# The chunks of a unit take turns inside the contraction loop, in the projection and the first gates

## The chip, the core and the metric

The kernel runs on one core of a Trainium2 chip. The core has five engines that work in parallel, each on its own list of instructions in order: TensorE (PE, matmuls), VectorE (DVE), ScalarE (ACT), GpSimd (POOL) and SyncE (SP, which here issues loads). They wait for each other through semaphores. The metric is the time of one execution on the device in microseconds; smaller is better.

## The reference

Two residual layers over 2048 prompt frames and 64 sample frames with 1024 channels, all in float32. Layer 1 is a convolution module, layer 2 a spatial gating unit.

```python
# layer 1: h = rmsnorm(x)
a, g, z = split(h @ w_in)                  # 1024 -> 3 x 1024
c = a * sigmoid(g)
y = causal_depthwise_conv31(c)             # + 30 rows of history
x = x + rmsnorm((silu(layernorm(y)) * silu(z)) @ w_out)
# layer 2: h = rmsnorm(x)
u, v = split(gelu(h @ w_uv)); z = h @ w_z  # 1024 -> 3 x 2048
v = layernorm(v)
s = u * (W_s[group] @ v + b[group]) * silu(z)   # W_s 128 x 128 per 256 channels
x = x + rmsnorm(s @ w_out)
```

Outputs are x for both sets of frames, the last 30 rows of c, and the normalised v of the sample frames.

## The kernel before

Every large product is made of three matmuls on rounded parts: a float32 operand is split into a high part (a copy to a rounded type, made by ACT) and a low part (the remainder, made by DVE), and the product is high x high + high x low + low x high. The helper `three` (L1365) issues them; its first two matmuls have the same stationary block (the first operand) and the third another one.

The 17 tiles of 128 frames are worked in two halves, of 1024 frames (8 tiles) and 1088. A half is cut into chunks of columns, as one bank of PSUM holds 512: two chunks of 512 in the first half, and three of 364, 364 and 360 in the second.

**Projection (layer 1, both halves, PE `a_chunk`, L1381).** A unit n is one block of 128 output channels, in the order g, a, z for each of 8 channel blocks: 24 units in each half, 48 in all. Its stationary blocks are Wh[k] and Wl[k], k = 0 to 7, its moving operands the normalised input HAh and HAl. For a chunk, 24 matmuls (8 values of k, three each) go to one PSUM bank; then the next chunk of the unit meets the same weights. Six banks are used in turn (`a_pos`, `a_free`). A chunk of g is evicted by ACT with a sigmoid to `cs` (L824), a chunk of a by DVE, which multiplies it with cs (L1074), a chunk of z by ACT with silu to `zc` (L829). Weights have three buffers: SP loads `raw` for unit n + 3 when unit n is finished, ACT copies unit n + 2 to Wh (`a_high`), DVE makes Wl of unit n + 2 (`a_low`). ACT's list (L816) has for unit n: evict chunk 0, copy the weights of unit n + 2, evict the other chunks. DVE's list (L1060) has: some taps of the convolution, the Wl of unit n + 2, the product for chunk 0, more taps, and so on. In units 26 to 33 both also convert a piece of the output weights (Woh, Wol). With units 43 to 47 the first output tiles begin on PE: `o_transpose` (L1401) after chunk 0 of units 43 and 44, and so on. A transpose of the second half of a tile waits for the statistics that DVE took of the first half (L1095).

**Taps.** The convolution runs on DVE alone, one pass over a block for each of its 31 taps (L1053), 16 blocks, 496 passes. `tap_plan` (L42) spreads them: 7 in each unit of the projection from unit 6 on (4 from unit 44), 2 or 3 at each tile of the V stage, 3 + 4 + 4 in each round of the first gates, until none is left. The plan puts 280 in the projection, 76 in the V stage and 140 in the gates.

**Then** the output product of layer 1 and the second normalisation (O stage), v of layer 2 (V stage), and the gates (U stage), for the first half; the same for the second half; and last the output product of layer 2.

**Gates (U stage, PE `u_unit`, L1538).** 16 rounds j in each half. A round has unit 2j (channels of u, evicted by ACT with gelu to `gu`), the mixing of v (`u_mixing`, L1567, 8 or 9 small matmuls), and unit 2j + 1 (channels of z, silu to `sz`); in round 0 both units come ahead of the mixing. The units are built as in the projection, with Uh, Ul, HBh and HBl, and in the first half with two chunks and four banks. DVE's round is (L1275):

```python
u_gate(h, j - 1, 1)          # m *= sz, both chunks
fill(("U", j, 0))            # 3 taps
v_norm(h, j)                 # vt, two passes: the mixing waits for it
u_low(n + 2)
u_add_bias(h, j)
fill(("U", j, 1))            # 4 taps
u_mixed(h, j); u_gate(h, j, 0)
u_low(n + 3)                 # waits for u_high(n + 3)
fill(("U", j, 2))            # 4 taps
```

ACT's is, for each unit n: evict chunk 0, `u_high(n + 2)` (L950), evict chunk 1. In rounds 11 to 14 both engines also convert pieces of the next weights. `ahead` (after units 26 to 31) puts transposes of the next half's output tiles between chunks.

The order is all written out by hand; each engine runs its list in the order of the code.

Of the kernel before, what the change touches and what calls it, by code (L numbers as in the profile page):

```python
# [14 lines left out]
KD = D // P  # L15
KB = EB // P
JA = EA // P
NTILES = 17
# [7 lines left out]
CHUNKS = (((0, 512), (512, 512)), ((0, 364), (364, 364), (728, 360)))  # L26
NCH = (2, 3)
UNITS_A = 3 * JA
# [9 lines left out]
def rows(t):  # L38
    return N_SAMPLE if t == NTILES - 1 else P
# [20 lines left out]
def build(nc, x, wa_in, wa_out, wb_v, wb_uz, wb_out, hist, conv_w, chan_par, pre_g, post_g, b_gb, ws_t, s_bias,  # L60
# [14 lines left out]
    with ctx:  # L75
# [16 lines left out]
        def sem(name):  # L92
            return ctx.enter_context(nc.semaphore(name))
# [30 lines left out]
        HAh = [r("HAh0", [P, KD, WIDTH[0]], f32r)]  # L124
        HAl = [r("HAl0", [P, KD, WIDTH[0]], f32r)]
# [10 lines left out]
        HBh, HBl = [], []  # L136
# [36 lines left out]
        Wh, Wl, raw = [], [], []  # L173
# [48 lines left out]
        Uh, Ul, rawu = [], [], []  # L222
# [23 lines left out]
        PS = ctx.enter_context(nc.psum_tensor("PS", [P, 8, 512], fp32))  # L246
# [4 lines left out]
        def kp(ap):  # L251
# [5 lines left out]
        n1_g, n1_sq, n1_eps, n1_r, n1_sc, n1_tr, n1_hi, n1_lo = (sem(f"n1_{n}") for n in  # L257
            ("g", "sq", "eps", "r", "sc", "tr", "hi", "lo"))
        a_raw = [sem(f"a_raw{i}") for i in range(3)]
        a_hi, a_lo, a_mm, a_sig, a_prod, a_zs = (sem(f"a_{n}") for n in ("hi", "lo", "mm", "sig", "prod", "zs"))  # L260
# [22 lines left out]
        u_hi, u_lo, u_mm, u_gel, u_silu, u_mu, u_mz = (sem(f"u_{n}") for n in  # L283
            ("hi", "lo", "mm", "gel", "silu", "mu", "mz"))
# [23 lines left out]
        def y_use(t):  # L308
            return 1 + sum(1 for u in range(t) if y_slot(u) == y_slot(t))

        def y_slot(t):
            return (t - TILES[half_of(t)][0]) % 3
# [7 lines left out]
        a_pos, a_free, count = {}, [], {"sig": 0, "prod": 0, "zs": 0}  # L320
        a_order = [(n, c) for c in range(2) for n in range(3)]
        a_order += [(n, c) for n in range(3, 2 * UNITS_A) for c in range(NCH[n // UNITS_A])]
        for n, c in a_order:
            kind = ("sig", "prod", "zs")[n % 3]
# [8 lines left out]
        a_done = {"sig": a_sig, "prod": a_prod, "zs": a_zs}  # L333
        A_BANKS = 6
# [25 lines left out]
        u_ring = (4, 5)  # L360
        mix_at = (4, 5)
        u_first, u_free, count = [], [], {"gel": 0, "silu": 0}
        for n in range(4 * KB):
            u_first.append(len(u_free))
            kind = ("gel", "silu")[n % 2]
# [4 lines left out]
        u_done = {"gel": u_gel, "silu": u_silu}  # L370
# [4 lines left out]
        def u_bank(h, p):  # L375
            return (p - u_first[2 * KB * h]) % u_ring[h]
# [17 lines left out]
        def half_of(t):  # L394
            return 0 if t < 8 else 1
# [968 lines left out]
        def _(pe):  # L1364
            def three(out, wh, wl, xh, xl, start, stop):  # L1365
                nc.tensor.matmul(out, wh, xh, start=start, stop=False)  # L1366
                nc.tensor.matmul(out, wh, xl, start=False, stop=False)  # L1367
                return nc.tensor.matmul(out, wl, xh, start=False, stop=stop)  # L1368

            def n1_transpose(t):  # L1370
                n = rows(t)
                pe.wait_ge(n1_sc, t + 1)
                if t >= 8 or t >= 2:
                    pe.wait_ge(n1_lo, t if t >= 8 else t - 1)
                b = 4 if t < 8 and t % 2 else 6
                for k in range(KD):
                    last = nc.tensor.transpose(banks(b)[:, k * P:k * P + n], xn[t % 2][0:n, k * P:(k + 1) * P],  # L1377
                                               ident[0:n, 0:n])
                last.then_inc(n1_tr, 1)

            def a_chunk(n, c):  # L1381
                h, s = n // UNITS_A, n % 3
                c0, w = CHUNKS[h][c]
                p = a_pos[n, c]
                if c == 0:
                    pe.wait_ge(a_lo, n + 1)
                if p >= A_BANKS:
                    kind, v = a_free[p - A_BANKS]
                    pe.wait_ge(a_done[kind], v)
                if n == 0:  # L1390
                    pe.wait_ge(n1_lo, 4 * (c + 1))
                if n == UNITS_A and c == 0:
                    pe.wait_ge(n1_lo, NTILES)
                for k in range(KD):
                    last = three(PS[:, p % A_BANKS, 0:w], Wh[s][:, k, :], Wl[s][:, k, :], HAh[h][:, k, c0:c0 + w],
                                 HAl[h][:, k, c0:c0 + w], k == 0, k == KD - 1)
                last.then_inc(a_mm, 1)
                if 0 <= p - 2 < 9:
                    n1_transpose(6 + p)

            def o_transpose(t, half):  # L1401
                y, n = ob[half_of(t)].yb[y_slot(t)], rows(t)
                if half == 0:
                    pe.wait_ge(o_ldy[y_slot(t)], 16 * y_use(t))
                if t == 0 and half == 0:
                    pe.wait_ge(n1_lo, NTILES)
                if t == 8 and half == 0:
                    pe.wait_ge(v_gel, V_DONE[0])
                if t > 0 or half == 1:
                    pe.wait_ge(o_bn, 2 * t + half)  # L1410
                for k in range(4):
                    last = nc.tensor.transpose(PS[0:n, 6, k * P:(k + 1) * P], y[:, 4 * half + k, 0:n], ident)  # L1412
                last.then_inc(o_ytr, 1)

            def o_spread(t):
                n, s = rows(t), t % 2
                pe.wait_ge(o_rm, t + 1)
                if t >= 1:
                    pe.wait_ge(o_nrm, t)
                for i, column in enumerate((rs3, rm3)):  # L1420
                    last = nc.tensor.matmul(PS[:, 7, i * n:(i + 1) * n], column[0:n, s:s + 1].to_broadcast([n, P]),  # L1421
                                            ident[0:n, 0:n], start=True, stop=True)
                last.then_inc(o_bc, 1)
# [88 lines left out]
            def v_stage(h):  # L1512
# [14 lines left out]
                for q in range(NQ):  # L1527
                    for i in range(4 if q == 0 else 0, n):
# [6 lines left out]
                            done = v_product(h, q, i, k)  # L1535
                        done.then_inc(v_mm, 1)

            def u_unit(h, n):  # L1538
                s = n % 3
                pe.wait_ge(u_lo, n + 1)  # L1540
                for c, (c0, w) in enumerate(CHUNKS[h]):
                    p = u_first[n] + c
                    local = p - u_first[2 * KB * h]
                    if local >= u_ring[h]:
                        kind, v = u_free[p - u_ring[h]]
                        pe.wait_ge(u_done[kind], v)
                    elif local == 0:
                        pe.wait_ge(v_gel, V_DONE[h])
                    for k in range(KD):
                        last = three(PS[:, local % u_ring[h], 0:w], Uh[s][:, k, :], Ul[s][:, k, :],  # L1550
                                     HBh[h][:, k, c0:c0 + w], HBl[h][:, k, c0:c0 + w], k == 0, k == KD - 1)
                    last.then_inc(u_mm, 1)
                    if h == 0:
                        ahead(n, c)

            def ahead(n, c):

                if (n, c) == (29, 0):
                    o_spread(8)
                if (n, c) == (31, 0):  # L1560
                    o_spread(9)
                if (n, c) in ((26, 1), (29, 0), (31, 0)):
                    o_transpose(8 + (n - 26) // 2, 0)
                if (n, c) in ((27, 0), (29, 1), (31, 1)):
                    o_transpose(8 + (n - 27) // 2, 1)
# [39 lines left out]
            for t in range(5):  # L1605
                n1_transpose(t)
            for n, c in a_order:
                a_chunk(n, c)
                if (n, c) == (0, 0):
                    n1_transpose(5)  # L1610
                    n1_transpose(6)
                if (n, c) == (1, 0):
                    n1_transpose(7)

                if (n, c) in ((43, 0), (44, 2), (46, 0)):
                    o_transpose((n - 43 + 1) // 2, 0)
                if (n, c) in ((45, 0), (46, 1)):
                    o_spread(n - 45)
                if (n, c) in ((44, 0), (45, 2), (47, 0)):
                    o_transpose((n - 43) // 2, 1)  # L1620
# [76 lines left out]
```

## Time and profile before

| | us |
|---|---|
| median of 3 runs | 2417.61 (2415.47 to 2418.39) |
| the profiled execution | 2414.95 |
| its span | 2413.1 |
| PE busy | 2351.5 |
| weight loads busy | 2053.7 |
| DVE busy | 1449.3 |
| ACT busy | 674.6 |

The busy time of an engine is the sum over its instructions, with overlaps counted once. The ends of matmuls are modelled in the profile, so the step from one matmul's start to the next says more than the length of one. PEclk is the granted clock of PE as a share of 2.4 GHz: 1.00 is that level and 0.50 is 1.2 GHz. The stages lie on the span thus: projection to about 610 us, O stage to 700, V stage to 880, first gates to 1290; the second O, V and U stages to 2020; the last product behind them.

### The profile page before, as it was taken

To read this page: it belongs to the slowest core of one execution; us is meant where nothing else is said; L and a number is where in the kernel's file an instruction comes from. 1 tells how busy PE (TensorE), PEld (TensorE's weight loads), DVE (VectorE), ACT (ScalarE), POOL (GpSimd) and SP (SyncE) were. 2 spreads that over 40 slices of the span, in tenths; PEclk is the share of its full clock that TensorE was granted. 3 is DMA by queue.
4 is the path that set the end of the run, shared out by engine and by line. 5 is a ranking of instruction groups with operands and counts; after the bars stand their busy time and mean duration, and the time that the engine had idled before them with its cause. 6 is when DMAs were issued, how large, how long until landed. Compare 5 with 4: busy or idle time off the path is not lost.

```text
span 2413.1 us, 27653 instructions
## 1 busy us (share of the span) xinstructions
PE 2351.5 (97%) x11824; PEld 2053.7 (85%) x11824; DVE 1449.3 (60%) x1395; ACT 674.6 (28%) x955; POOL 233.4 (10%) x419
## 2 busy tenths in 40 slices
PE   7899999999999998999989999999999998999998
PEld 6788899999887887888778877889999998888885
DVE  5599999995769879999946742224334444222221
ACT  5322223222542112222324531112222333111110
POOL 1100000001211110000001210011000000000000
PEclk9999999999999999999989999999999999999999
DMA  4323244232552213333334442113222344322220
GB/s 167 122 93 100 98 136 143 94 125 76 185 192 104 95 68 106 112 101 113 126 120 140 137 147 95 65 53 100 85 86 89 116 135 166 110 97 91 92 92 22
DMA packets 113818, 265.05 MB, mean 110 GB/s; under 512 B 15776, under 2 KB 51872, under 8 KB 111648
## 3 DMA queue, kind: packets, MB, share of 16 engines
q1 hardware_dynamic: 90208, 184.64, 23.3%
q0 software_dynamic: 23488, 78.64, 9.5%
q8 instruction: 93, 1.52, 0.3%
q14 instruction: 29, 0.24, 0.0%
HBM read 184.86 MB, written 78.75 MB: 109 GB/s over the span
## 4 chain that ended last, share of the span: by engine, by line
PE 92%; DVE 4%; DMA 2%; ACT 1%; issue 1%; POOL 0%; SPq 0%; DVEq 0%; ACTq 0%
PE PS L1366 29%; PE PS L1367 29%; PE PS L1368 29%; PE PS L1573 3%; DVE acc L1053 2%; PE PS L1412 1%; PE PS L1434 1%; PE PS L1377 1%; DMA raw<-wa_in_in 0%; PE PS L1421 0%; DMA zb<-silu_z_scratch 0%; DMA xt<-x_in 0%; DVE m L1272 0%; DMA rawb<-wb_out_in 0%; DVE Ul L1017 0%
## 5 line engine op out<-in xcount | busy, mean ns | idle before, releaser
L1053 DVE SCALAR_TENSOR_TENSOR acc<-cp,cw,acc 128x1024 f32<-128x1024 f32 (+1 forms) x480 | 639.4, 1332 | 12.6
L1366 PE MATMUL PS<-HBh,Uh 128*128 128x512 f32 (+2 forms) x1280 | 457.6, 357 | 1.6 <-ACT vb L931 1.6
L1367 PE MATMUL PS<-HBl,Uh 128*128 128x512 f32 (+2 forms) x1280 | 453.4, 354 | 0.0
L1368 PE MATMUL PS<-HBh,Ul 128*128 128x512 f32 (+2 forms) x1280 | 453.4, 354 | 0.0
L1366 PE MATMUL PS<-HAh,Wh 128*128 128x512 f32 (+2 forms) x960 | 341.7, 356 | 0.5 <-DVE HAl L1017 0.5
L1367 PE MATMUL PS<-HAl,Wh 128*128 128x512 f32 (+2 forms) x960 | 340.0, 354 | 0.0
L1368 PE MATMUL PS<-HAh,Wl 128*128 128x512 f32 (+2 forms) x960 | 339.8, 354 | 0.0
L1366 PEld LDWEIGHTS PS<-HBh,Uh 128*128 128x128 f32 x1280 | 241.9, 189 | 23.4 <-issue 2.6
L1368 PEld LDWEIGHTS PS<-HBh,Ul 128*128 128x128 f32 x1280 | 241.6, 189 | 20.7
L1367 PEld LDWEIGHTS PS<-HBl,Uh 128*128 128x128 f32 x1280 | 241.8, 189 | 20.0 <-issue 0.2
L1366 PE MATMUL PS<-Wbh,s7h 128*128 128x512 f32 (+1 forms) x544 | 212.6, 391 | 7.4 <-DVE s7l L1017 7.4
L1366 PE MATMUL PS<-Vh,HBh 128*128 128x512 f32 (+1 forms) x544 | 212.5, 391 | 1.8 <-DVE Vl L1017 1.7
L1367 PE MATMUL PS<-Wbl,s7h 128*128 128x512 f32 (+1 forms) x544 | 212.5, 391 | 0.0
L1368 PE MATMUL PS<-Wbh,s7l 128*128 128x512 f32 (+1 forms) x544 | 212.2, 390 | 0.0
L1367 PE MATMUL PS<-Vl,HBh 128*128 128x512 f32 (+1 forms) x544 | 211.8, 389 | 0.0
L1368 PE MATMUL PS<-Vh,HBl 128*128 128x512 f32 (+1 forms) x544 | 211.7, 389 | 0.0
L1366 PEld LDWEIGHTS PS<-HAh,Wh 128*128 128x128 f32 x960 | 181.4, 189 | 15.8 <-issue 0.7
L1368 PEld LDWEIGHTS PS<-HAh,Wl 128*128 128x128 f32 x960 | 181.1, 189 | 15.3
L1367 PEld LDWEIGHTS PS<-HAl,Wh 128*128 128x128 f32 x960 | 181.3, 189 | 14.8
L1353 DVE TENSOR_TENSOR t<-PS,gpb 128x1024 f32<-128x1024 f32 (+1 forms) x17 | 20.8, 1224 | 238.5 <-ACT t7b L797 238.5
L1206 DVE BATCH_NORM_STATS2 vbs<-vb 128x6 f32<-128x512 f32 (+1 forms) x68 | 47.1, 692 | 153.9 <-ACT vb L931 153.7
L947 ACT ACTIVATE sz<-PS 128x512 f32<-128x512 f32 (+2 forms) x80 | 41.8, 523 | 338.6 <-PE PS L1368 338.6
(116 smaller groups left out, 3036.6 us busy)
## 6 DMA issues: line engine op xcount, KB each, us to landing
rawu<-wb_uz_in SPq DMA_DIRECT2D x64, 512.0 KB, 3.5
raw<-wa_in_in SPq DMA_DIRECT2D x48, 512.0 KB, 3.5
rawv<-wb_v_in SPq DMA_DIRECT2D x64, 256.0 KB, 4.8
v_scratch<-vb POOLq DMA_DIRECT2D x64, 256.0 KB, 2.6
vt<-v_scratch SPq DMA_DIRECT2D x32, 512.0 KB, 4.0
s_scratch<-m POOLq DMA_DIRECT2D x32, 512.0 KB, 3.9
st<-s_scratch SPq DMA_DIRECT2D x16, 1024.0 KB, 4.9
xt<-x_in SPq DMA_DIRECT2D x16, 512.0 KB, 4.4
```

What stands on the lines that cost most here:

```text
L947: nc.scalar.activation(to[:, c0:c0 + w], PS[:, u_bank(h, p), 0:w], (ACT.Gelu, ACT.Silu)[m])\
L1053: ins = nc.vector.scalar_tensor_tensor(out=a, in0=c[:, k:k + w], scalar=cw[:, j, k:k + 1], in1=a, op0=ALU.mult, op1=ALU.add)
L1206: nc.vector.bn_stats(vbs[0:m, i, q, :], vb[u % 5][0:m, :]).then_inc(v_bn, 1)
L1353: nc.vector.tensor_tensor(t7[0:n, :], banks(2 * b_pair(t))[0:n, :], gpb[0:n, :], ALU.mult).then_inc(b_pm, 1)
L1366: nc.tensor.matmul(out, wh, xh, start=start, stop=False)
L1367: nc.tensor.matmul(out, wh, xl, start=False, stop=False)
L1368: return nc.tensor.matmul(out, wl, xh, start=False, stop=stop)
L1377: last = nc.tensor.transpose(banks(b)[:, k * P:k * P + n], xn[t % 2][0:n, k * P:(k + 1) * P], ident[0:n, 0:n])
L1412: last = nc.tensor.transpose(PS[0:n, 6, k * P:(k + 1) * P], y[:, 4 * half + k, 0:n], ident)
L1434: last = nc.tensor.transpose(banks(4)[:, k * P:k * P + n], ob[half_of(t)].xn[t % 2][0:n, k * P:(k + 1) * P], ident[0:n, 0:n])
L1573: last = nc.tensor.matmul(PS[:, mix_at[h] + i // 4, i % 4 * P:i % 4 * P + n], vt[0:n, i, :], wst[0:n, j // 2, 0:n], start=True, stop=True)
```

## The change

In units 6 to 41 of the projection and units 4 to 25 of the first gates the loops change places. For each stationary block all chunks of the unit follow each other, each to its own bank; so the banks of all chunks are waited for ahead of the unit, and all chunks of the unit are complete only with its last matmuls. The other units are issued as they were, and so are all lists of the other engines.

```diff
@@ -1398,6 +1398,24 @@
                 if 0 <= p - 2 < 9:
                     n1_transpose(6 + p)
 
+            def a_unit(n):
+
+                h, s = n // UNITS_A, n % 3
+                pe.wait_ge(a_lo, n + 1)
+                if n == UNITS_A:
+                    pe.wait_ge(n1_lo, NTILES)
+                for c in range(NCH[h]):
+                    kind, v = a_free[a_pos[n, c] - A_BANKS]
+                    pe.wait_ge(a_done[kind], v)
+                for k in range(KD):
+                    for i, (w, src) in enumerate(((Wh, HAh), (Wh, HAl), (Wl, HAh))):
+                        for c, (c0, width) in enumerate(CHUNKS[h]):
+                            last = nc.tensor.matmul(PS[:, a_pos[n, c] % A_BANKS, 0:width], w[s][:, k, :],
+                                                    src[h][:, k, c0:c0 + width], start=k == 0 and i == 0,
+                                                    stop=k == KD - 1 and i == 2)
+                            if k == KD - 1 and i == 2:
+                                last.then_inc(a_mm, 1)
+
             def o_transpose(t, half):
                 y, n = ob[half_of(t)].yb[y_slot(t)], rows(t)
                 if half == 0:
@@ -1535,7 +1553,26 @@
                             done = v_product(h, q, i, k)
                         done.then_inc(v_mm, 1)
 
+            def u_together(n):
+
+                s = n % 3
+                pe.wait_ge(u_lo, n + 1)
+                for c in range(2):
+                    kind, v = u_free[u_first[n] + c - u_ring[0]]
+                    pe.wait_ge(u_done[kind], v)
+                for k in range(KD):
+                    for i, (w, src) in enumerate(((Uh, HBh), (Uh, HBl), (Ul, HBh))):
+                        for c, (c0, width) in enumerate(CHUNKS[0]):
+                            last = nc.tensor.matmul(PS[:, u_bank(0, u_first[n] + c), 0:width], w[s][:, k, :],
+                                                    src[0][:, k, c0:c0 + width], start=k == 0 and i == 0,
+                                                    stop=k == KD - 1 and i == 2)
+                            if k == KD - 1 and i == 2:
+                                last.then_inc(u_mm, 1)
+
             def u_unit(h, n):
+                if 4 <= n < 26:
+                    u_together(n)
+                    return
                 s = n % 3
                 pe.wait_ge(u_lo, n + 1)
                 for c, (c0, w) in enumerate(CHUNKS[h]):
@@ -1605,6 +1642,10 @@
             for t in range(5):
                 n1_transpose(t)
             for n, c in a_order:
+                if 6 <= n < 42:
+                    if c == 0:
+                        a_unit(n)
+                    continue
                 a_chunk(n, c)
                 if (n, c) == (0, 0):
                     n1_transpose(5)
```

The lists of DVE, ACT and SP are the same before and after. On PE, unit 5 of the first gates (round 2, odd) began thus before; the names are moving operand, stationary block, and a numbered buffer each:

```order
L1573 MATMUL PS<-wst_156,vt_153 128x128 [waits u_mev,u_vn]
L1573 MATMUL PS<-wst_156,vt_153 128x128 x7
L1366 MATMUL PS<-HBh0_74,Uh2_166 128x512 [waits u_silu,u_lo]
L1367 MATMUL PS<-HBl0_75,Uh2_166 128x512
L1368 MATMUL PS<-HBh0_74,Ul2_167 128x512
```

and now:

```order
L1610 MATMUL PS<-wst_156,vt_153 128x128 [waits u_mev,u_vn]
L1610 MATMUL PS<-wst_156,vt_153 128x128 x7
L1566 MATMUL PS<-HBh0_74,Uh2_166 128x512 [waits u_silu,u_lo]
L1566 MATMUL PS<-HBh0_74,Uh2_166 128x512
L1566 MATMUL PS<-HBl0_75,Uh2_166 128x512 x2
L1566 MATMUL PS<-HBh0_74,Ul2_167 128x512 x2
L1566 MATMUL PS<-HBh0_74,Uh2_166 128x512 x2
```

Where the three products of chunk 0 stood alone, each of them is now issued for both chunks; the second wait for u_silu, which stood in the middle of the unit ahead of chunk 1, stands at its head.

In the projection, on PE, unit 41 (second half, three chunks, the last that is changed) began so before:

```order
L1366 MATMUL PS<-HAh1_69,Wh2_111 128x364 [waits a_sig,a_lo]
L1367 MATMUL PS<-HAl1_70,Wh2_111 128x364
L1368 MATMUL PS<-HAh1_69,Wl2_112 128x364
L1366 MATMUL PS<-HAh1_69,Wh2_111 128x364
L1367 MATMUL PS<-HAl1_70,Wh2_111 128x364
```

and now:

```order
L1413 MATMUL PS<-HAh1_69,Wh2_111 128x364 [waits a_sig,a_lo]
L1413 MATMUL PS<-HAh1_69,Wh2_111 128x364
L1413 MATMUL PS<-HAh1_69,Wh2_111 128x360
L1413 MATMUL PS<-HAl1_70,Wh2_111 128x364 x2
L1413 MATMUL PS<-HAl1_70,Wh2_111 128x360
L1413 MATMUL PS<-HAh1_69,Wl2_112 128x364 x2
L1413 MATMUL PS<-HAh1_69,Wl2_112 128x360
```

The three chunks share each block, and the first of them is complete with the third last matmul of the unit, where it was complete after a third of it.

## Rows read from the trace of the kernel before

**Rows 1.** Page, part 1: engine, busy us (share of the span) xinstructions.

```profile
PE 2351.5 (97%) x11824; PEld 2053.7 (85%) x11824; DVE 1449.3 (60%) x1395; ACT 674.6 (28%) x955; POOL 233.4 (10%) x419
```

**Rows 2.** Windows: stretch, length, busy us (x) of PE, PEld, DVE, ACT, POOL; PEclk; DMA.

```profile
200.00:300.00 100.00, 100.00 (x443) 82.84 (x442) 95.33 (x81) 23.77 (x27) 6.14 (x8) 1.00 0.31 101
300.00:400.00 100.00, 100.00 (x588) 98.44 (x587) 92.01 (x80) 30.93 (x38) 8.33 (x12) 1.00 0.39 132
949.00:1189.00 240.00, 237.76 (x1124) 197.75 (x1123) 235.34 (x194) 73.29 (x85) 13.72 (x16) 1.00 0.36 110
```

**Rows 3.** Weight loads by form: shape, count, busy us, mean ns, idle before.

```profile
L1366 PEld LDWEIGHTS PS<-HAh,Wh 128*128 128x128 f32 x960 | 181.4, 189 | 15.8 <-issue 0.7
L1367 PEld LDWEIGHTS PS<-HAl,Wh 128*128 128x128 f32 x960 | 181.3, 189 | 14.8
```

**Rows 4.** Timeline, PE, gates: start us, us, engine, line, out<-in, shape, count.

```profile
1020.80 2.00 PE L1573 MATMUL PS<-wst,vt 128*128 128x128 f32 x16
1022.56 0.48 PE L1366 MATMUL PS<-HBh,Uh 128*128 128x512 f32 x1
...
1024.73 0.39 PE L1366 MATMUL PS<-HBh,Uh 128*128 128x512 f32 x1
1024.96 0.39 PE L1367 MATMUL PS<-HBl,Uh 128*128 128x512 f32 x1
1025.19 0.39 PE L1368 MATMUL PS<-HBh,Ul 128*128 128x512 f32 x1
...
1032.89 0.39 PE L1366 MATMUL PS<-HBh,Uh 128*128 128x512 f32 x1
```

**Rows 5.** Timeline, PE, end of the projection.

```profile
536.59 0.33 PE L1366 MATMUL PS<-HAh,Wh 128*128 128x364 f32 x1
...
540.42 0.33 PE L1368 MATMUL PS<-HAh,Wl 128*128 128x364 f32 x1
...
552.93 0.60 PE L1412 MATMUL PS<-con,yb 128*128 128x128 f32 x4
```

**Rows 6.** Timeline, ACT, gates; in brackets the idle time before and its releaser.

```profile
1028.33 0.60 ACT L947 ACTIVATE sz<-PS 128x512 f32<-128x512 f32 x1 [5.44 <-PE PS L1368]
1028.83 1.06 ACT L904 ACTIVATE Uh<-rawu 128x1024 fp32r<-128x1024 f32 x1
1033.77 0.60 ACT L947 ACTIVATE sz<-PS 128x512 f32<-128x512 f32 x1 [3.89 <-PE PS L1368]
```

**Rows 7.** Timeline, DVE, gates.

```profile
1030.09 1.22 DVE L1017 TENSOR_TENSOR Ul<-rawu,Uh 128x1024 fp32r<-128x1024 f32 x1
1031.22 5.63 DVE L1053 SCALAR_TENSOR_TENSOR acc<-cp,cw,acc 128x1118 f32<-128x1118 f32 x4
1036.77 1.22 DVE L1272 TENSOR_TENSOR m<-m,sz 128x1024 f32<-128x1024 f32 x1
...
1043.29 1.23 DVE L1228 TENSOR_TENSOR vt<-vt,vrs 128x1024 f32<-128x1024 f32 x1
```

**Rows 8.** Chain of waits in order of time: start us, us, piece.

```profile
949.68 1.84 PE PS L1573 x16
...
1139.46 1.78 PE PS L1573 x16
```

**Rows 9.** Timeline, PE, around the first mixing after a long wait.

```profile
923.01 3.78 PE L1573 MATMUL PS<-wst,vt 128*128 128x128 f32 x16 [6.23 <-DVE vt L1228]
```

**Rows 10.** Windows, PE alone: busy us (x), PEclk, DMA share, GB/s.

```profile
1224.00:1228.00 4.00, 4.00 (x12) 0.50 0.00 0
```

**Rows 11.** Timeline, PE, the transpose in that stretch.

```profile
1223.96 1.12 PE L1412 MATMUL PS<-con,yb 128*128 128x128 f32 x4 [3.50 <-DVE bst L1095]
```

**Rows 12.** Timeline, DVE, end of the projection.

```profile
518.28 1.22 DVE L1017 TENSOR_TENSOR Wl<-raw,Wh 128x1024 fp32r<-128x1024 f32 x1 [1.45 <-ACT Wh L814]
...
530.27 1.23 DVE L1017 TENSOR_TENSOR Wl<-raw,Wh 128x1024 fp32r<-128x1024 f32 x1 [0.95 <-ACT Wh L814]
...
550.60 0.69 DVE L1095 BATCH_NORM_STATS2 bst<-PS 128x6 f32<-128x512 f32 x1
```

## The prediction

> **What bounds the kernel now.** I read the page's first part, then stretches of 100 us and more, then the weight loads by form, then the timelines of the two stages that the change touches, and last the chain of waits. The page says that TensorE (PE) is busy for 97% of the span [rows 1], but a busy PE only says that matmuls follow each other. In the timeline of the gates a 512-wide matmul starts every (1032.89 - 1024.73) / 36 = 0.2267 us [rows 4]. At the granted clock 1.00, which is the level of 2.4 GHz, 512 columns alone take 0.2133, so at most 0.0134 us a matmul is anything else. For the 364-wide ones of the second half it is (540.42 - 536.59) / 23 = 0.1665 us against 0.1517, so 0.0148 [rows 5]. PE is thus close to what its columns cost, and only those hundredths are there for the change to win.
>
> VectorE (DVE) is the second full engine, and only where the convolution's taps run: 95.3 of 100 us in the projection's first half, 235.3 of 240 in the first gates [rows 2]. In the gates the two engines run level. A round (two units and one mixing) takes (1139.46 - 949.68) / 8 = 23.72 us on PE [rows 8], and DVE has no idle time in it: Ul at 1030.09, four taps from 1031.22, the gate at 1036.77, three taps, the two vt passes until 1043.29 + 1.23 = 1044.52 [rows 7], and the next mixing, which waits for vt, is due on PE at about 1044.5. A delay of DVE here reaches PE with no slack.
>
> **What the change removes.** No instruction goes: PE has the same matmuls, in another order, and each matmul brings its own load of the stationary block. That the load is not dropped when the block stays the same can be read in the trace: L1366 and L1367 both use Wh[k], one behind the other, and still L1367 has 960 loads of 189 ns, as many and as long as L1366 [rows 3]. Nor is the second of such a pair sooner: 1024.73, 1024.96, 1025.19 are the same step, though the first step keeps the block and the second changes it [rows 4]. So I cost the removal at 0. Its bound: in a unit of two chunks 32 of 48 loads are repeats, in one of three chunks 56 of 72. With 18 + 22 units of the former and 18 of the latter that is 1280 x 0.0134 + 1008 x 0.0148 = 32 us at the very most; below nothing there is no reason, since the columns and the loads are the same.
>
> The Trainium skill (TensorE: Matmul & The Clock Gate, "Step-by-step: what each phase is for") says that weights are loaded apart from the matmul so that one load can serve many matmuls; by that rule the repeated loads could go. Its section "Back-to-back issue gap" puts a warm 512-wide matmul at N / 2.4 + 2.5 ns, 216 ns, which as an estimate would give 11 ns for each of them. The trace has the load in every repeated pair, so it is a rival here and not in the sum.
>
> **What it adds: later evictions.** With k outside and the chunks inside, the first chunk of a unit is complete one matmul before the last one, no longer half a unit (or two thirds) earlier. ScalarE (ACT) does, in this order: evict chunk 0, copy the weights of unit n + 2 (Uh, Wh), evict the rest. DVE waits for that copy to make Ul or Wl. All that is queued behind this wait on DVE is late too.
>
> *First gates.* Before, the silu of chunk 0 of the odd unit starts at 1028.33 and Uh is done at 1028.83 + 1.06 = 1029.89; DVE takes Ul at 1030.09, back to back. The unit is finished when the silu of chunk 1 starts, 1033.77 [rows 6]. After, chunk 0 is evicted from 1033.77 - 0.23 = 1033.54, Uh is done 0.50 + 1.06 later, at 1035.10, and DVE stands idle from 1030.09 to 1035.10: 5.0 us. Behind Ul stand 14.43 us of work up to the end of vt (1044.52 - 1030.09) [rows 7], and the next mixing waits for it: 1049.5, when PE has finished its even unit at 1033.6 + 48 x 0.2267 = 1044.5. PE idles 5.0 us. It is no delay that is made once: the next odd unit can't start before this mixing, and DVE's next Ul waits for the end of that unit. The new round, from mixing to mixing, is 1.76 for the mixing [rows 4], 48 x 0.2267 + 0.1 = 11.0 for the odd unit, 1.53 until Uh is there and 14.45 behind it: 28.7 against 23.72. The changed odd units are 5, 7, ..., 25, which is 11. Behind unit 25 one tap is left instead of seven (the stage has 140, at 11 a round), which takes 8 us from that path, and vt is in time. So 10 rounds at 5.0 = 50 us. The same wait behind the even units (Ul of n + 2 follows vt) comes when DVE is already late, and costs nothing. The two Wol passes in round 11 stand in before as well.
>
> *The clock in these rounds.* In before a wait of 6.23 us ahead of a mixing makes that mixing 3.78 long instead of 2.00 [rows 4, 9], and the next mixing starts 949.68 - 923.01 = 26.67 us later, 2.95 more than a round [rows 8, 9]. A wait of 3.50 ahead of a transpose is followed by a granted clock of 0.50, the level of 1.2 GHz, with 12 matmuls in 4 us [rows 10, 11]. Waits of 5.0 lie between the two, so I expect half the clock for some us behind each. I take 2.7 us a time, between 0 (the clock stays) and 2.95: 10 x 2.7 = 27.
>
> *Projection, middle.* Wl comes at 0.50 + 1.06 + 1.22 = 2.8 us after the end of unit n (durations of rows 6, 7) and is needed at the start of unit n + 2, a whole unit (10.9 or 12 us) later. The last product of a three-chunk unit, with some five taps and a Wl ahead of it on DVE, has that unit of time as well, which holds by one or two us. DVE's idle time is 4.7 in 100 us [rows 2], about 1.5 in three units, so it still gets round. I take 0; the bound is 1 us in each of the 12 groups of three units, 12 us.
>
> *Projection, end.* Here DVE has no unit of time left. The Wl made at 518.28 waits for the copy behind chunk 0 of the last ganged unit (its idle time, 1.45, ends at ACT Wh) [rows 12]. That chunk is now complete two chunks less two matmuls later, 48 x 0.1665 - 0.33 = 7.7: Wl at 525.9. From there to the end of the batch statistics DVE has 550.60 + 0.69 - 518.28 = 33.0 us, of them 0.95 idle at 530.27, which goes: 32.1. The statistics end at 558.0. PE's transpose of y, in its place at 552.93 [rows 5], waits for them: 5.1 us, and 2.7 for the clock by the same rows. What is behind it (mean, spread, first output tiles) hangs on PE's own end of unit 44 and moves with it. 7.8 us.
>
> **Sum.** Against the profiled execution, 2414.95 us (span 2413.1 and 1.85 around it): + 50 + 27 + 7.8 = 2500. The median of the runs shown, 2417.61, is 0.1% above that execution; I don't add it.
>
> **Rivals.**
> 1. The clock stays up in the 5 us waits. For it: the rows have no wait of exactly this length that recurs every 29 us; against it: 3.50 was enough once [rows 10, 11]. 2414.95 + 50 + 5 = 2470.
> 2. Repeated loads are skipped after all and the step falls to the columns' time. Against it: rows 3 and 4. In the projection 576 x 0.0134 + 1008 x 0.0148 = 22.6, in the gates half of 9.4, since the even unit only waits longer. 2500 - 27 = 2473.
> 3. DVE gets round no more in the projection's middle either. For it: 95.3% [rows 2]; against it: the slack above. Up to 12 more: 2506 to 2512, with the clock.
> 4. The other side: faster. The place is DVE's Ul in the gates, the price 5 us a round, and it decides if Uh is not held by chunk 0, so that DVE meets it by 1030.1 as now. Then nothing is added, and with the skipped loads the time is 2415 - 32 = 2383. Against it: ACT works in order, and rows 6 and 7 show Ul directly behind Uh.
> 5. Like 4, but the loads stay: the change of order alone, about 2415. Same objection.
>
> **How the numbers follow.** Forecast as summed 0.53, its own range 2485 to 2515; rival 1 0.18; rival 2 0.07; rival 3 0.13; rival 4 0.05; rival 5 0.04. The time is 2500. The range takes in rivals 1 to 3 and the bounds of the clock: 2460 to 2522. Beyond 0.2% (5 us, about what a measurement tells from no change): slower 0.91, faster 0.05, same 0.04.
>
> **What would show it.** In the changed profile: 11824 weight loads as now, and 512-wide matmuls 0.227 apart also where the block stays (else rival 2). DVE's Ul in the gates idle some 3.5 to 5 us behind ACT Uh in rounds 2 to 11; mixings 29 apart without the clock, 31 to 32 with it; the granted clock at 0.50 for some us behind each. One wait of about 5 us at a transpose of y near 553. No difference from 600 to 945 but that shift, and none behind the first gates. If the mixings stay 23.7 apart, the forecast is wrong; if they are 28.7 apart at clock 1.00, only its clock term is.

## The result, and the profile after

The changed kernel takes 2500.92 us (median of 4 runs, 2498.14 to 2503.33), the kernel before 2416.54 in the same comparison: 1.0352 times as long, 95% interval 1.0339 to 1.0366. The profiled execution took 2499.46, its span is 2497.7.

The page after, part 1, as in [rows 1], and the granted clock in 40 slices:

```profile
PE 2377.7 (95%) x11824; PEld 2077.2 (83%) x11824; DVE 1450.0 (58%) x1395; ACT 668.2 (27%) x955; POOL 239.6 (10%) x419
...
PEclk9999999999999999888889999999999999999999
```

The count of matmuls and of weight loads is the one of before, 11824 each. The span grew by 84.6 us. PE's busy time grew by 26.2 of them, with the same matmuls, which goes with the lower clock; the other 58.4 are idle time of PE. The clock says where, in the slices of the first gates.

There, what the mixings (L1610 after, L1573 before) do on PE, by the timeline (start, length, engine, line, names, shapes, count, idle time before and who ended it):

```profile
1017.71 3.78 PE L1610 MATMUL PS<-wst,vt 128*128 128x128 f32 x16 [5.00 <-DVE vt L1228]
...
1048.48 3.78 PE L1610 MATMUL PS<-wst,vt 128*128 128x128 f32 x16 [5.01 <-DVE vt L1228]
```

They are 30.8 us apart where the rows of before had 23.72 [rows 8]. PE stands 5.0 us ahead of each, and each runs at half speed (3.78 against 2.00 in [rows 4]). The waits of PE in this stretch, and the stretch in windows (PE alone, then granted clock):

```profile
PE PS L1610 <- DVE vt L1228: 51.0, 10, 7.3
```

```profile
958.00:1266.00 308.00, 256.95 (x1123) 0.89 0.28 86
```

Ten waits, 51.0 us, ahead of the mixings of rounds 3 to 12: seven of 5.0, two of 4.36, and the last of 7.28. Of that last one 2.24 us stood there before the change too (the Wol passes of round 11), so the change added 48.8. The clock behind a wait, here in the 4 us from the second mixing above on (windows, as before):

```profile
1048.00:1052.00 4.00, 3.52 (x17) 0.50 0.00 0
```

What is ahead of them is read on ACT and DVE, between the two mixings above. ACT:

```profile
1032.41 0.60 ACT L947 ACTIVATE sz<-PS 128x512 f32<-128x512 f32 x1 [16.56 <-PE PS L1566]
1032.90 1.05 ACT L904 ACTIVATE Uh<-rawu 128x1024 fp32r<-128x1024 f32 x1
1033.85 0.59 ACT L947 ACTIVATE sz<-PS 128x512 f32<-128x512 f32 x1
```

and DVE:

```profile
1025.38 1.23 DVE L1272 TENSOR_TENSOR m<-m,gu 128x1024 f32<-128x1024 f32 x1
1033.99 1.23 DVE L1017 TENSOR_TENSOR Ul<-rawu,Uh 128x1024 fp32r<-128x1024 f32 x1 [7.38 <-ACT Uh L904]
1035.13 5.64 DVE L1053 SCALAR_TENSOR_TENSOR acc<-cp,cw,acc 128x1118 f32<-128x1118 f32 x4
1040.68 1.22 DVE L1272 TENSOR_TENSOR m<-m,sz 128x1024 f32<-128x1024 f32 x1
...
1047.21 1.22 DVE L1228 TENSOR_TENSOR vt<-vt,vrs 128x1024 f32<-128x1024 f32 x1
```

The two evictions of the silu lie 1.44 us apart, with Uh between them; in [rows 6] they were 5.44 apart. DVE is ready for Ul at 1026.6 and stands 7.38 us until Uh is there. Then its 14.4 us of work follow without a gap, vt ends at 1048.43, and the mixing starts 0.05 later. Of the 7.38, 5.0 come back as PE's wait; the rest is PE's half clock, which makes the odd unit end later.

The end of the projection, DVE and PE (compare [rows 12] and the last of [rows 5]):

```profile
526.74 1.23 DVE L1017 TENSOR_TENSOR Wl<-raw,Wh 128x1024 fp32r<-128x1024 f32 x1 [2.35 <-ACT Wh L814]
...
557.95 0.69 DVE L1095 BATCH_NORM_STATS2 bst<-PS 128x6 f32<-128x512 f32 x1
```

```profile
558.70 1.12 PE L1430 MATMUL PS<-con,yb 128*128 128x128 f32 x4 [4.81 <-DVE bst L1095]
```

Wl is 8.5 us later than before, the statistics 7.4, and PE waits 4.8 us for them.

The weight loads of the changed units, by form (count, busy us, mean ns, idle):

```profile
L1413 PEld LDWEIGHTS PS<-HAh,Wh 128*128 128x128 f32 x720 | 128.9, 188 | 11.3
L1413 PEld LDWEIGHTS PS<-HAl,Wh 128*128 128x128 f32 x720 | 128.9, 188 | 11.2
```

One load for each matmul, of the same length as ever, also where two or three chunks share the block. The step did not shrink either:

```profile
1024.28 0.61 PE L1566 MATMUL PS<-HBh,Uh 128*128 128x512 f32 x2
...
1041.96 0.61 PE L1566 MATMUL PS<-HBh,Uh 128*128 128x512 f32 x2
```

Between these two starts lie 39 pairs: 17.68 / 78 = 0.2267 us a matmul, the step of before.

One thing was not expected. Round 12 of the gates took 32.4 us (in the chain of waits, from the mixing at 1265.63 to that at 1298.01) where the forecast had no stall. DVE's late Ul and its last tap, the store of y (on POOL's queue), the load of y and PE's transpose behind unit 26:

```profile
1282.51 1.23 DVE L1017 TENSOR_TENSOR Ul<-rawu,Uh 128x1024 fp32r<-128x1024 f32 x1 [7.45 <-ACT Uh L904]
...
1285.92 1.38 DVE L1053 SCALAR_TENSOR_TENSOR acc<-cp,cw,acc 128x1118 f32<-128x1118 f32 x1
```

```profile
1287.61 0.89 POOL L695 DMA_DIRECT2D y_scratch<-acc  x1 [26.91 <-DVE acc L1053]
```

```profile
1291.94 0.33 SPq L459 DMA_DIRECT2D yb<-y_scratch  x1
```

```profile
1296.90 1.11 PE L1430 MATMUL PS<-con,yb 128*128 128x128 f32 x4 [4.90 <-DMA yb<-y_scratch]
```

The last tap ends at 1287.3; only then is the last block of y stored, and the load that PE's transpose needs goes out at 1291.94. PE waits 4.9 us.

### The profile page after: what moved, and what is told of

The parts are those of the page before. It is cut to its first block, busy times and chain, and to the rows that moved or that the text cites. A ratio compares the mean times of both kernels' runs of the same rounds, so it can differ in the third digit from the quotient of the medians.

```text
span 2497.7 us, 27671 instructions
## 1 busy us (share of the span) xinstructions
PE 2377.7 (95%) x11824; PEld 2077.2 (83%) x11824; DVE 1450.0 (58%) x1395; ACT 668.2 (27%) x955; POOL 239.6 (10%) x419
## 4 chain that ended last, share of the span: by engine, by line
PE 86%; DVE 9%; DMA 2%; ACT 1%; issue 1%; POOL 0%; SPq 0%; DVEq 0%; ACTq 0%
PE PS L1366 20%; PE PS L1367 19%; PE PS L1368 19%; PE PS L1413 16%; PE PS L1566 5%; DVE acc L1053 5%; PE PS L1610 3%; DVE Ul L1017 1%; PE PS L1430 1%; DVE m L1272 1%; PE PS L1452 1%; PE PS L1377 1%; DVE vt L1228 1%; ACT Uh L904 1%; DVE vt L1224 1%
## 5 line engine op out<-in xcount | busy, mean ns | idle before, releaser
L1366 PE MATMUL PS<-HBh,Uh 128*128 128x364 f32 (+2 forms) x928 | 319.1, 344 | 1.6 <-ACT vb L931 1.6
L1367 PE MATMUL PS<-HBl,Uh 128*128 128x364 f32 (+2 forms) x928 | 315.9, 340 | 0.0
L1368 PE MATMUL PS<-HBh,Ul 128*128 128x364 f32 (+2 forms) x928 | 315.8, 340 | 0.0
L1413 PE MATMUL PS<-HAh,Wl 128*128 128x364 f32 (+1 forms) x720 | 183.9, 353 | 0.0
L1413 PE MATMUL PS<-HAh,Wh 128*128 128x364 f32 (+1 forms) x720 | 183.8, 353 | 0.0
L1413 PE MATMUL PS<-HAl,Wh 128*128 128x364 f32 (+1 forms) x720 | 183.8, 353 | 0.0
L1368 PEld LDWEIGHTS PS<-HBh,Ul 128*128 128x128 f32 x928 | 175.1, 189 | 6.7
L1017 DVE TENSOR_TENSOR Ul<-rawu,Uh 128x1024 fp32r<-128x1024 f32 x64 | 78.3, 1224 | 130.9 <-ACT Uh L904 130.9
L1610 PE MATMUL PS<-wst,vt 128*128 128x128 f32 x544 | 90.0, 331 | 57.3 <-DVE vt L1228 57.3
L1610 PEld LDWEIGHTS PS<-wst,vt 128*128 128x128 f32 x544 | 85.0, 240 | 64.3 <-DVE vt L1228 62.1
```

The lines of the kernel that those rows point to most:

```text
L1017: nc.vector.tensor_tensor(out, full, hi.bitcast(fp32), ALU.subtract).then_inc(done, 1)
L1413: last = nc.tensor.matmul(PS[:, a_pos[n, c] % A_BANKS, 0:width], w[s][:, k, :], src[h][:, k, c0:c0 + width], start=k == 0 and i == 0, stop ...
L1610: last = nc.tensor.matmul(PS[:, mix_at[h] + i // 4, i % 4 * P:i % 4 * P + n], vt[0:n, i, :], wst[0:n, j // 2, 0:n], start=True, stop=True)
```

## The experiments

The theory: nothing in PE's order costs time, and nothing in it saves any. The loss is that chunk 0 is complete at the end of the unit, that ACT copies the weights of unit n + 2 only behind its eviction, and that DVE waits for that copy with work behind it that PE needs. The rivals: the order itself is slow (banks that are waited for at the unit's head, later evictions), or repeated stationary blocks are a saving that the waits hid.

**Which half of the change.** In `e1` the condition in `u_unit` never holds; in `e2` the one in the loop over `a_order` never does.

```diff
-                if 4 <= n < 26:
+                if False:
                     u_together(n)
```

> Only the projection (units 6 to 41) has its chunks inside; the gates are issued as before. Theory (DVE is late at the end of the projection, one wait of PE for the statistics, and half the clock behind it): 7.7 us more than before, 2424. Rival (the ganged order itself is slow, by later evictions or by the banks that are waited for at the head of a unit): its share of the loss by changed matmuls, 2160 of 3216, so some 57 us more, 2473. Rival (the stationary block is kept, which the gates' wait hides): less than 2416.

> Only the gates (units 4 to 25 of the first half) have their chunks inside; the projection as before. Theory (DVE's Ul waits for Uh, which waits for the eviction of chunk 0; ten rounds of 5 us, the clock, and the end of this stage): 2501 - 7.7 = 2493. Rival (by share of changed matmuls): 2444.

Measured: e1 2421.06, 1.0029 of before (1.0013 to 1.0045), which is 3 to 11 us and holds the 7.7; PE's wait for the statistics is there again, 4.8 us. e2 2492.2, 1.0323 (1.0303 to 1.0342), 78 us. The losses add up (7 + 78 against 84), and they don't follow the matmuls: the projection has two thirds of the changed ones and a twelfth of the loss. The rival of shares falls.

**Only ACT's order.** In `e3` PE's order is the changed one, and ACT copies Uh first in units 4 to 25 of the gates:

```diff
                         to = (gu[h], sz)[m]
+                        if 2 * j + m + 2 < 2 * KB and (4 <= n < 26):
+                            u_high(n + 2)
                         for c, (c0, w) in enumerate(CHUNKS[h]):
...
-                            if c == 0 and 2 * j + m + 2 < 2 * KB:
+                            if c == 0 and 2 * j + m + 2 < 2 * KB and not (4 <= n < 26):
                                 u_high(n + 2)
```

> The changed kernel, but in units 4 to 25 of the gates ACT copies Uh of unit n + 2 ahead of the eviction of chunk 0 and no longer behind it. PE's order stays the changed one. Theory: DVE meets Uh in time again, mixings 23.7 us apart, only the projection's 7.7 us stay: 2424, perhaps a few us less, as Uh now comes earlier than in before. Rival (the loss sits in PE's order or in both banks being waited for at the head of the unit): no change, about 2500. Rival (the other evictions, 5 us late, hold DVE's gate passes): mixings still 25 or more apart, 2440 to 2480.

Measured: 2428.58, 1.0058 (1.0036 to 1.008). So 72 of the 84 us go with one copy of ACT moved in each unit. The mixings, by the chain of waits of this run:

```profile
1056.66 1.78 PE PS L1612 x16
1080.22 1.78 PE PS L1612 x16
...
1174.62 1.78 PE PS L1612 x16
```

23.6 us apart, with the gates' units ganged. The time is 4 us above the forecast. A part is the mixing of round 12, which is still late:

```profile
1203.19 3.78 PE L1612 MATMUL PS<-wst,vt 128*128 128x128 f32 x16 [5.01 <-DVE vt L1230]
```

It is 28.6 us behind the one of round 11; before it was 26.0. In round 11 DVE waits 2.8 us for Woh, which ACT still copied behind chunk 0.

**The half clock apart from the wait.** In `e4` PE works through its waits:

```diff
+                    if h == 0 and 3 <= j < 13:
+                        for _ in range(22):
+                            nc.tensor.matmul(PS[:, 7, :], Uh[n % 3][:, 0, :], HBh[0][:, 0, 0:512], start=True, stop=True)
                     u_mixing(h, j)
```

> The changed kernel, with 22 more matmuls (512 wide, 5.0 us, to a bank that nobody reads) ahead of the mixing in rounds 3 to 12, so that PE works where it waited. Theory (the wait itself costs 5.0 us a round, the half clock behind it another 2.1): the granted clock stays at 1.00, mixings 28.7 apart, some 20 us less than the changed kernel, 2480. Rival (the half clock costs nothing, since DVE sets the round): no difference, 2501. Rival (PE, not DVE, sets the round): + 50 us, 2551.

Measured: 2479.38, 1.027 (1.0248 to 1.0292), 21.5 us less than the changed kernel with 220 matmuls more. Two mixings of its chain, and its window of PE (busy, granted clock):

```profile
1045.78 2.05 PE PS L1610 x16
1074.63 2.05 PE PS L1610 x16
```

```profile
1016.00:1265.00 249.00, 246.58 (x1153) 1.00 0.30 94
```

They are 28.85 apart at a clock of 1.00, where the forecast's round without the clock was 28.7. So of the 7.05 us that a round lost (30.77 against 23.72), 5.1 are the wait and 1.9 the half clock behind it. From the mixing of round 2 to that of round 12 it took 290.2 us and the changed kernel 307.6, 17.4 for nine prices of the clock; the tenth price and rounds 12 to 14 have the rest of the 21.5.

**Odd and even units.** Both have the projection as before.

```diff
-                if 4 <= n < 26:
+                if 4 <= n < 26 and n % 2 == 1:
                     u_together(n)
```

> Projection as before; in the gates only the odd units (5 to 25) have their chunks inside, the even ones take turns as before. Theory (the wait is the Ul of the odd unit, which follows the eviction of its chunk 0; the even units add nothing once DVE is late): the same as with both, 2492. Rival (each ganged unit adds its part): half of the gates' loss, 2455.

> Projection as before; in the gates only the even units (4 to 24) have their chunks inside. Here Ul stands behind vt, and Uh comes 1.5 us after the unit's end instead of before it. Theory: DVE, which has no idle time in a round, stands 1.5 us and hands half of it on: 0.75 us in each of 11 rounds, 8 us, no clock: 2425. Rival (as the prediction has it, the even units cost nothing): 2417. Rival (a share of the matmuls): 2455.

Measured: odd units alone 2490.45, 1.0319 (1.0304 to 1.0334), as with both. Even units alone (`n % 2 == 0`) 2423.25, 1.0036 (1.0022 to 1.0051), 5 to 12 us. The odd units carry the loss. The even ones are free beside them, but not by themselves: DVE then waits a little for Uh behind vt, and PE's waits for vt are

```profile
PE PS L1610 <- DVE vt L1228: 6.5, 8, 1.7
```

ahead of the mixings of rounds 3 to 11, eight of 1.7 us and less. Ahead of the mixing of round 12 it waits 2.81 us, where it was 2.24 before.

**The end of the stage.** `e7` is the changed kernel with `4 <= n < 24` in `u_unit`.

> The changed kernel with the ganged units of the gates ending at 23 instead of 25. The trace after shows a wait of 4.9 us for y at the transpose behind unit 26, which the prediction has not. Theory: the last taps of the convolution stand behind the Ul that waits for unit 25, so y's last block is stored and loaded late; with units 24 and 25 as before the ten rounds stay as they are and this wait goes, with the clock behind it: 6 to 7 us less, 2494. Rival (the wait comes from the rounds being late at all): no difference, 2501.

Measured: 2494.24, 1.0332 (1.0316 to 1.0347), 6.7 us less than the changed kernel by the medians. The two were measured in different comparisons, each against the kernel before; by the ratios it is 4.8 us, and their intervals overlap. The time alone is weak evidence, and the trace is the better one. Its chain has the mixings of rounds 12 and 13 at

```profile
1269.61 3.79 PE PS L1610 x16
1296.65 1.79 PE PS L1610 x16
```

They are 27.0 us apart, not 32.4, and its waits between 1200 and 1400 have none for y any more. The ten rounds before are as they were.

**Copies first in the kernel before.** `e8` has PE's order of before, and the edit of e3 for every unit of both gates.

> The kernel before, order of PE unchanged, but in both gates ACT copies Uh of unit n + 2 ahead of the eviction of chunk 0 of every unit n. Theory (DVE's waits for Uh are what makes it late where PE waits: 4.3 us ahead of the statistics at 1222 and 1252, 3.2 at 932): the waits of 3.5 and 4.9 of PE there shrink, and the clock stays up: 5 to 13 us less than before, 2404 to 2412. Rival (Uh isn't on the path there): 2417.

Measured: 2400.99, 0.9942 (0.9928 to 0.9957), 14 us less than before, just beyond what was expected. The waits of PE from 1190 to 1290 us, in the kernel before,

```profile
PE PS L1421 <- DVE rm L1103: 4.9, 1, 4.9
PE PS L1412 <- DVE bst L1095: 3.5, 1, 3.5
```

are in this kernel

```profile
PE PS L1423 <- DVE rm L1105: 0.7, 1, 0.7
PE PS L1414 <- DMA yb<-y_scratch: 0.6, 1, 0.6
PE PS L1414 <- DVE bst L1097: 0.2, 1, 0.2
```

**Is the changed order worth anything once ACT is out of the way?** Three kernels in which ACT copies first everywhere (`a_high` of unit n + 2 ahead of chunk 0 in the projection too, which is the part of the edit shown here, and Uh in all units of both gates, as in e8): `e9` with the changed order on PE, `e10` with the one of before, `e11` as e9 with Woh and Wbh of the gates' rounds 11 to 14 also first.

```diff
                 p = a_pos[n, c]
+                if c == 0 and 6 <= n + 2 < 2 * UNITS_A:
+                    a_high(n + 2)
                 if m == 0:
                     act.wait_ge(a_mm, p + 1)
```

> The changed order of PE, with the copies of unit n + 2 (Uh in both gates, Wh in the projection from unit 6) ahead of the eviction of chunk 0. Theory (late copies are the loss, but the rest of ACT's and DVE's work behind chunk 0 comes late too; the order itself neither costs nor saves): like the same ACT order on the kernel before plus what Woh and Wol, the products and the statistics still wait, 2405 to 2420. Rival (repeated stationary blocks are a saving that the waits hid): less than 2398, the time of the kernel before with Uh first.

> The order of PE as before, with all copies of unit n + 2 first (Uh in both gates, Wh in the projection). Theory: in the projection PE hardly waits for DVE, so Wh first adds nothing to what Uh first gave: 2401. Rival (Wh first frees DVE at the end of the projection, 0.6 and 0.5 us of waits): 2399.

> As the run with both copies first and the changed order, and in rounds 11 to 14 of the gates ACT's copies of the output weights (Woh, Wbh) also stand ahead of chunk 0. With Uh first alone the mixing of round 12 was still 2.5 us late against before, since DVE's Wol waits for the second Woh behind chunk 0. Theory: 2.5 us and the half clock behind it less than that run, 4 to 5 us. Rival (that mixing is late for another reason): no difference.

Measured: e9 2413.4, 0.9987 (0.9979 to 0.9996); e10 2400.45, 0.9945 (0.9933 to 0.9958); e11 2404.9, 0.9957 (0.9945 to 0.9969). The same round of the gates by their timelines, first e9, chunks inside:

```profile
1116.84 1.95 PE L1614 MATMUL PS<-wst,vt 128*128 128x128 f32 x16
1140.40 1.95 PE L1614 MATMUL PS<-wst,vt 128*128 128x128 f32 x16
```

and e10, chunks in turn:

```profile
1115.63 1.95 PE L1577 MATMUL PS<-wst,vt 128*128 128x128 f32 x16
1139.19 1.95 PE L1577 MATMUL PS<-wst,vt 128*128 128x128 f32 x16
```

Both are 23.56 us. So a round in which PE does not wait is as long with its stationary blocks repeated as without; this was the last form of the rival with a hidden saving. e11 gains 8.5 us on e9, more than the 4 to 5 expected, so the copies of the output weights behind chunk 0 were what made round 12 late, with more behind it than I counted (the clock had been low twice there). e11 is still some 4 us above e10. Their traces place it, one profile of each: 0.4 us in the projection up to the first transpose of y, 3.0 from there to the first mixing, where e11's PE waits 1.5 us for the statistics and e10's doesn't, and 0.8 in the gates. Behind the gates the two are the same, 1136.5 us. The statistics are thus a part; the rest of the 3.0 no run takes apart. e8 and e10 can't be told from each other: Wh first adds nothing.

## Why the prediction was right, and where it was not

The forecast was 2500, its range 2460 to 2522, and the measured median is 2500.92. The mechanism of the main loss was right; that the total fits to 1 us is luck, since the terms are off by more and their misses cancel.

*The removal, costed at 0.* Confirmed twice: one load per matmul, and 23.56 us a round in either order. In the projection, from the last transposes of the input (106.97 before, 107.37 after) to the first transposes of y (540.58, 541.38) it is 433.6 us before and 434.0 after, over 2160 changed matmuls. The 32 us of the bound are not there, and rival 2 falls. The Trainium skill (TensorE: Matmul & The Clock Gate, "Step-by-step: what each phase is for") has the load apart from the matmul so that one load can serve many matmuls. In these kernels it served one: 11824 loads for 11824 matmuls in either order.

*The wait in the gates, 10 x 5.0 = 50.* Measured 51.0 in ten waits, 48.8 of it new, and 28.85 a round with the clock held up, against 28.7. The mechanism is shown by e3 (ACT's order alone) and by e5 (odd units alone).

*The clock there, 10 x 2.7 = 27.* Right in kind, too large: e4 gives 21.5 at most, and 1.9 a time in the first nine rounds. I took the price from longer waits ahead of other work (2.95 in [rows 8, 9]). Rival 1, the clock staying up, fell: the granted clock was 0.50 behind each of the ten waits.

*The end of the projection, 7.8.* PE waited 4.8 us, forecast 5.1, and e1 puts the whole at 3 to 11 us. I had put no cost on the projection's middle, and rival 3 falls with the 434.0 above.

*The step that failed: "vt is in time", so nothing behind unit 25.* vt was in time. But I followed only vt out of DVE's late Ul, and not the one tap that also stands behind it: with it the last block of y is finished, stored and loaded again, and PE's next transpose needs it. From the mixing of round 12 to the one of round 15 the kernel took 95.90 us and not 86.85 as before, 9.05 more; the forecast had the last of the ten clock prices for it, 2.7, so it misses 6.4 here. Without units 24 and 25 (e7) the wait for y is gone. From the mixing of round 2 to that of round 12 the kernel lost 68.2 us, where the forecast had 50 + 9 x 2.7 = 74.3, 6.1 too much. The two misses cancel in the sum.

*Even units, costed at 0.* True in the changed kernel and not as a rule: alone they cost 5 to 12 us (e6).

*The other side.* For rivals 4 and 5 Uh should not have been held by chunk 0. It was; with Uh first (e3) all but some 5 us of the gates' loss goes, and nothing is gained.

## What to carry to other kernels

A loop order on one engine decides when its first result is complete, and the other engines' lists are written around that moment. Before such an order is changed, look for what stands behind the first eviction on the evicting engine and doesn't need it: here one copy, whose late arrival cost 72 of the 84 us, and which, moved ahead in the kernel before, makes that 0.6% faster (2400.99 against 2414.89). And from a late instruction follow every result behind it to its last reader, through stores and loads too, not only the one that waits next.

## What the runs showed of the hardware that was not expected

In the changed kernel waits of PE from 4.36 to 7.28 us ahead of a mixing were followed by a granted clock of 0.50 all ten times. That cost about 1.9 us each in the first nine, less than the 2.95 behind the 6.23 us wait of before. Shorter waits did it too: the granted clock was 0.50 behind one of 2.81 us in e6 and one of 2.63 us in e9, while behind the 2.24 us wait of before the mixing took 2.05 us, its length at the full clock. 22 matmuls whose result nobody reads, in the place of such a wait in each of ten rounds, made the kernel 0.9% faster (2479.38 against 2500.92).
